# Three layer normalisations with a mean of two chunks taken early, squares added up on VectorE, and the last down-projection steps by outputs

### What does this kernel compute?

```python
def _layernorm(x, g, b):
    mu = jnp.mean(xf, -1, keepdims=True)
    var = jnp.mean(jnp.square(xf - mu), -1, keepdims=True)
    return ((xf - mu) * lax.rsqrt(var + EPS) * g + b)

# layer 0: recurrent mixer and dense feed-forward; layer 1: mLSTM mixer and mixture of 8 experts
x = _layernorm(ALPHA * x + mix, ln1_g[layer], ln1_b[layer])
ffn = _swiglu(x, w1, w3, w2)          # layer 1: _moe(x, ...), top 2 of 8 experts
x = _layernorm(ALPHA * x + ffn, ln2_g[layer], ln2_b[layer])
```

### What does the change do?

Three of the four normalisations (0, 1, 2) are rearranged; the last keeps its form.

- PE takes a rough mean from the first two chunks of R (a matrix of 1/256 on 128 partitions) while later outputs are being made. DVE puts it off ALPHA * X for the other six chunks, a pair at a time, before their outputs are added, and off the first two in place. Squares are taken of these values, and the variance is the mean square less the square of the remaining mean.
- DVE adds squares and values of the chunks up to 6, so that PE sums one chunk of squares beside the last one (for values too) in normalisations 0 and 2.
- The last two inputs of the dense down projection are done output by output.
- Gain and bias are both applied by ScalarE, the high part before the full one; DVE multiplies by the reciprocal deviation alone.
- By-input projections start each chunk with the high parts before the low parts are there.
- The state updates for samples 5 to 7 come behind normalisation 2 on DVE.

```diff
+        SQ_ORDER = [[2, 3, 0, 1, 4, 5, 6, 7], [2, 3, 4, 0, 1, 5, 6, 7], [2, 3, 0, 1, 4, 5, 6, 7]]
...
+        SCALE_PARTS = [(0, 1), (1, 2), (2, 4), (4, 6), (6, 8)]
...
+                        pe.matmul(out, whi[:, g % NSPLIT, w], hi[:, c, :], start=(c == 0), stop=False)
+                        pe.matmul(out, wlo[:, g % NSPLIT, w], hi[:, c, :], start=False, stop=False)
                     pe.wait_ge(xl_ready, KD * stage + c + 1)
-                    w = slice(c * P, (c + 1) * P)
-                    for g in range(first, last):
-                        mm = split_product(outs[g - first], whi[:, g % NSPLIT, w], wlo[:, g % NSPLIT, w], hi[:, c, :], lo[:, c, :],
-                                           c == 0, c == KD - 1)
+                    for g, out in zip(range(first, last), outs):
+                        mm = pe.matmul(out, whi[:, g % NSPLIT, w], lo[:, c, :], start=False, stop=(c == KD - 1))
                         if c == KD - 1:
                             done(mm)
...
+            def shift_sum(n):
+
+                pe.wait_ge(part_ready, 1)
+                wait_taken(pe, ("mix", n, 1))
+                for k in range(2):
+                    pe.wait_ge(r_ready, KD * n + k + 1)
+                    mm = pe.matmul(shift_bank(n)[:, 0:N], part[:], R[:, k, :], start=(k == 0), stop=(k == 1))
+                mm.then_inc(shift_ready, 1)
...
+            def open_square_sums(n):
+
+                pe.wait_ge(based, 3 * (n + 1))
+                pe.wait_ge(shifted, n + 1)
+                job(("var", n))
+
+            def out_projection(first, stage, n):
+
+                projection(first, first + 3, stage)
+                shift_sum(n)
+                projection(first + 3, first + KD - 1, stage)
+                g = first + KD - 1
+                out = job(tiles[g][2])[:, 0:N]
+                open_sums(n)
+                open_square_sums(n)
+                pe.wait_ge(low_ready, g + 1)
+                hi, lo = Xin[stage]
+                for i, c in enumerate(OUT0_ORDER if stage == 1 else range(KD)):
+                    w = slice(c * P, (c + 1) * P)
+                    mm = split_product(out, whi[:, g % NSPLIT, w], wlo[:, g % NSPLIT, w], hi[:, c, :], lo[:, c, :],
+                                       i == 0, i == KD - 1)
+                    if i == 5:
+                        pe.wait_ge(dsum_ready, n // 2 + 1)
+                        pe.matmul(bank[J[("mean", n)] % 8][:, 0:N], ones, SQ[:, 7, :], start=True, stop=False)
+                done(mm)
+                pe.wait_ge(sqsum_ready, n + 1)
+                pe.matmul(bank[J[("var", n)] % 8][:, 0:N], ones, SQ[:, 0, :], start=True, stop=False)
+                done(centred_sum(n, 7))
+                done(square_sum_of(n, 7, stop=True))
...
-            projection(TOUT0, T13, 1)
-            layernorm(0)
-
+            out_projection(TOUT0, 1, 0)
...
+            for j in range(KD):
+                w = slice(j * P, (j + 1) * P)
+                for f in range(FD - 2, FD):
+                    g = T2 + f
+                    mm = split_product(outs[j], whi[:, g % NSPLIT, w], wlo[:, g % NSPLIT, w], Xh[:, f % KD, :], Xl[:, f % KD, :],
+                                       False, f == FD - 1)
+                done(mm)
+                if j == 2:
+                    shift_sum(1)
+                if j == 6:
+                    open_sums(1)
+                    centred_sum(1, 2)
+                    centred_sum(1, 3)
+            centred_sum(1, 4)
+            centred_sum(1, 5)
+            centred_sum(1, 6)
+            done(centred_sum(1, 7))
+            open_square_sums(1)
+            square_sum_of(1, 6, start=True)
+            square_sum_of(1, 7)
+            pe.wait_ge(sqsum_ready, 2)
+            for k in range(2):
+                mm = pe.matmul(bank[J[("var", 1)] % 8][:, 0:N], ones, SQ[:, k, :], start=False, stop=(k == 1))
+            done(mm)
...
-            projection(TOUT1, NT, 4)
-            layernorm(2)
+            out_projection(TOUT1, 4, 2)
...
+            def deviation(n):
+
+                see(act, ("mean", n))
+                act.wait_ge(sqsum_ready, n + 1)
+                A_(SQ[:, 2, :], bank[J[("mean", n)] % 8][:, 0:N], ACT.Square, scale=1.0 / D).then_inc(meansq_ready, 1)
+                act.wait_ge(var_ready, n + 1)
+                own.settle(A_(nm[:], nm[:], ACT.Ln, bias=eps))
+                A_(nm[:], nm[:], ACT.Exp, scale=-0.5).then_inc(rstd_ready, 1)
+
+            def gained(n, k):
+
+                act.wait_ge(scaled, scaled_at(n, k))
+                gain, shift = vec_(LN_OF[n][0], k), vec_(LN_OF[n][1], k)
+                if n < 2:
+                    A_(Xh[:, k, :], R[:, k, :], ACT.Identity, scale=gain, bias=shift).then_inc(xh_ready, 1)
+                A_(X[:, k, :], R[:, k, :], ACT.Identity, scale=gain, bias=shift).then_inc(x_ready, 1)
+
+            def layernorm(n, g=None):
+
+                deviation(n)
+                for k in range(KD):
+                    gained(n, k)
+                    if k == 5 and n < 2:
+                        round_tile(g)
...
+            square(0, 2)
+            round_tile(TOUT0 + 3 + NSPLIT)
+            for k in (3, 0, 1):
+                square(0, k)
+            for i in range(4, KD - 1):
+                round_tile(TOUT0 + i + NSPLIT)
+                square(0, i)
+            nc.scalar.preload_act_table_set("natural_log_exp_and_others")
+            square(0, 7)
+            layernorm(0, T13 + 3)
...
+            def base(n, k):
+
+                dve.wait_ge(shift_ready, n + 1)
...
+                V.scalar_tensor_tensor(out=R[:, k:k + 2, :], in0=X[:, k:k + 2, :], scalar=ALPHA,
+                                       in1=bc(shift_bank(n)[:, 0:N].unsqueeze(1), [P, 2, N]),
+                                       op0=ALU.mult, op1=ALU.subtract).then_inc(based, 1)
+
+            def centred_residual(n, k):
+
+                dve.wait_ge(based, 3 * n + k // 2)
+                V.tensor_tensor(R[:, k, :], R[:, k, :], see(dve, ("mix", n, k))[:, 0:N], ALU.add).then_inc(r_ready, 1)
...
+            def first_squares(n):
+
+                dve.wait_ge(sq_ready, max(squares_at(n, k) for k in range(4)))
+                own.settle(V.tensor_tensor(SQ[:, 0:2, :], SQ[:, 0:2, :], SQ[:, 2:4, :], ALU.add))
+
+            def more_squares(n):
+
+                dve.wait_ge(sq_ready, squares_at(n, 5))
+                return V.tensor_tensor(SQ[:, 0:2, :], SQ[:, 0:2, :], SQ[:, 4:6, :], ALU.add)
+
+            def last_squares(n):
+
+                own.settle(V.tensor_tensor(SQ[:, 0, :], SQ[:, 0, :], SQ[:, 1, :], ALU.add))
+                dve.wait_ge(sq_ready, squares_at(n, 6))
+                V.tensor_tensor(SQ[:, 0, :], SQ[:, 0, :], SQ[:, 6, :], ALU.add).then_inc(sqsum_ready, 1)
+
+            def sum_to_fifth(n):
+
+                dve.wait_ge(r_ready, KD * n + 6)
+                own.settle(V.tensor_tensor(SQ[:, 6:8, :], R[:, 2:4, :], R[:, 4:6, :], ALU.add))
+                own.settle(V.tensor_tensor(SQ[:, 7, :], SQ[:, 6, :], SQ[:, 7, :], ALU.add))
+
+            def sum_to_sixth(n):
+
+                dve.wait_ge(r_ready, KD * n + 7)
+                V.tensor_tensor(SQ[:, 7, :], SQ[:, 7, :], R[:, 6, :], ALU.add).then_inc(dsum_ready, 1)
...
+            def layernorm(n, g=None):
+
+                see(dve, ("var", n))
+                dve.wait_ge(meansq_ready, n + 1)
+                V.scalar_tensor_tensor(out=nm[:], in0=bank[J[("var", n)] % 8][:, 0:N], scalar=1.0 / D, in1=SQ[:, 2, :],
+                                       op0=ALU.mult, op1=ALU.subtract).then_inc(var_ready, 1)
+                own.settle(V.tensor_scalar(SQ[:, 3, :], see(dve, ("mean", n))[:, 0:N], 1.0 / D, None, ALU.mult))
+                dve.nop().then_inc(freed(("mean", n)), 1)
+                dve.wait_ge(sq_ready, KD * (n + 1))
+                own.start(less_mean(n, 0))
+                dve.wait_ge(var_ready, n + 1)
+                dve.nop().then_inc(freed(("var", n)), 1)
+                own.start(less_mean(n, 2))
+                own.wait()
+                dve.wait_ge(rstd_ready, n + 1)
+                scale(n, 0)
+                scale(n, 1)
+                scale(n, 2)
+                if n < 2:
+                    rest_of_x(n, 0)
+                own.start(less_mean(n, 4))
+                if n < 2:
+                    rest_of_x(n, 1)
+                own.wait()
+                scale(n, 3)
+                if n < 2:
+                    rest_of_x(n, 2)
+                own.start(less_mean(n, 6))
+                if n < 2:
+                    rest_of_x(n, 3)
+                own.wait()
+                scale(n, 4)
+                if n < 2:
+                    rest_of_x(n, 4)
+                    rest_of_x(n, 5)
+                    rest_of_tiles(g, g + 1)
+                    rest_of_x(n, 6)
+                    rest_of_x(n, 7)
+
+            def out_tile(n, k, g=None, state=None):
+
+                if k < 2:
+                    residual(n, k)
                 else:
```

(159 more changed lines are left out.)

56 lines of the change are left out of this document (37 added, 19 removed).

### What does the profiler show before the change?

How to read it: one execution, slowest core, us unless ns; L and a number is a source line. 1 busy time by engine, 2 the same in 40 slices (tenths; PEclk the granted TensorE clock), 3 DMA queues, 4 the chain that set the end, 5 groups by cost and what they waited for, 6 DMA issues and landing times.

```text
span 1606.3 us, 24275 instructions
## 1 busy us (share of the span) xinstructions
PE 1520.6 (95%) x8501; PEld 1316.3 (82%) x8501; DVE 1274.2 (79%) x1566; ACT 1098.1 (68%) x1387; POOL 32.9 (2%) x45
## 2 busy tenths in 40 slices
PE   6999899998889858999999999999999999999996
PEld 6888899998778846888888888888888888888885
DVE  4634566655755666999999999999999999999995
ACT  5436544444745745788788788788788888878884
POOL 0000000000001110000000000000000000000000
PEclk9999999999989988999999999999999999999998
DMA  8431655553424636999999999999999999999991
GB/s 331 151 128 67 184 184 184 210 216 138 176 104 158 221 149 233 374 381 350 370 379 346 377 379 347 376 370 348 379 379 354 367 376 352 373 378 354 371 371 57
DMA packets 54591, 455.52 MB, mean 284 GB/s; under 512 B 6992, under 2 KB 7192, under 8 KB 22272
## 3 DMA queue, kind: packets, MB, share of 16 engines
q1 hardware_dynamic: 47888, 423.74, 69.1%
q0 software_dynamic: 4096, 21.07, 3.7%
q10 hardware_dynamic: 2544, 9.86, 1.6%
HBM read 444.03 MB, written 10.62 MB: 283 GB/s over the span
## 4 chain that ended last, share of the span: by engine, by line
PE 80%; issue 12%; DVE 3%; ACT 2%; DMA 1%; ACTq 0%; POOL 0%; DVEq 0%; SPq 0%; POOLq 0%
PE bank L555 24%; PE bank L556 24%; PE bank L557 24%; PE bank L1100 1%; PE bank L802 1%; DMA arena<-xrows,row_at 1%; PE bank L550 1%; PE bank L671 1%; DVE wlo L1721 1%; DMA ring<-in_w_in 1%; ACT whi L1200 1%; PE bank L807 0%; PE bank L1070 0%; DVE arena L2024 0%; PE bank L1063 0%
## 5 line engine op out<-in xcount | busy, mean ns | idle before, releaser
L2297 DVE TENSOR_TENSOR wlo<-ring,whi 128x1024 fp32r<-128x1024 f32 x672 | 808.2, 1223 | 56.7 <-ACT whi L1644 14.5
L1644 ACT ACTIVATE whi<-ring 128x1024 fp32r<-128x1024 f32 x672 | 712.4, 1065 | 184.3 <-PE bank L557 182.4
L555 PE MATMUL bank<-whi,high 128*128 128x512 f32 x1344 | 531.7, 396 | 1.4 <-DVE low L2379 1.4
L557 PE MATMUL bank<-whi,low 128*128 128x512 f32 x1344 | 524.9, 391 | 0.0
L556 PE MATMUL bank<-wlo,high 128*128 128x512 f32 x1344 | 524.3, 390 | 0.0
L555 PE MATMUL bank<-high,whi 128*128 128x264 f32 x1008 | 298.3, 296 | 28.8 <-DVE wlo L1721 12.8
L557 PEld LDWEIGHTS bank<-whi,low 128*128 128x128 f32 x1344 | 252.8, 188 | 53.5
L555 PEld LDWEIGHTS bank<-whi,high 128*128 128x128 f32 x1344 | 253.1, 188 | 53.0 <-DVE low L2379 1.8
L556 PEld LDWEIGHTS bank<-wlo,high 128*128 128x128 f32 x1344 | 253.3, 188 | 50.7
L556 PE MATMUL bank<-low,whi 128*128 128x264 f32 x1008 | 292.9, 291 | 0.0
L557 PE MATMUL bank<-high,wlo 128*128 128x264 f32 x1008 | 292.6, 290 | 0.0
(11 more groups left out here) (324 smaller groups left out, 969.2 us busy)
## 6 DMA issues: line engine op xcount, KB each, us to landing
ring<-in_w_moe SPq DMA_DIRECT2D x224, 1536.0 KB, 8.4
ring<-in_w_in SPq DMA_DIRECT2D x25, 1024.0 KB, 5.1
ring<-in_w SPq DMA_DIRECT2D x22, 1024.0 KB, 4.8
ring<-in_w SPq DMA_DIRECT2D x7, 1536.0 KB, 6.7
ring<-in_w_out SPq DMA_DIRECT2D x4, 1536.0 KB, 6.6
state<-in_state ACTq DMA_DIRECT2D x1, 4096.0 KB, 12.7
arena<-vrows POOLq DMA_DIRECT2D x8, 512.0 KB, 5.8
o_Cs<-state POOLq DMA_DIRECT2D x1, 4096.0 KB, 12.1
```

The lines of the kernel that those rows point to most:

```text
L555: pe.matmul(out, xh, wh, start=start, stop=False)
L557: return pe.matmul(out, xl, wh, start=False, stop=stop)
L1644: A_(whi[:, g % NSPLIT, :], ring[:, s % RING, (g % 3) * D:(g % 3 + 1) * D], ACT.Copy).then_inc(whi_ready, 1)
L2297: V.tensor_tensor(wlo[:, g % NSPLIT, :], ring[:, s % RING, (g % 3) * D:(g % 3 + 1) * D], whi[:, g % NSPLIT, :].bitcast(F32), ALU.subtract) ...
```

### How fast was the old version?

| what | value |
|---|---|
| median of three runs | 1603.55 us |
| profiled execution, its own time | 1608.27 us |
| span of its profile | 1606.3 us, 24275 instructions, granted clock 0.973 |
| busy in the span | PE 1520.6 us (95%), weight load 1316.3, DVE 1274.2 (79%), ScalarE 1098.1 (68%) |
| chain of waits that ended last | PE 80%, issue 12%, DVE 3%, ScalarE 2%, DMA 1% |
| 176 to 188 us (normalisation 0) | PE busy 7.69 of 12.00, granted clock 0.96 |
| 188 to 200 us | PE busy 12.00, granted clock 0.76 |
| 392 to 406 us (normalisation 1) | PE busy 9.70 of 14.00, granted clock 0.87 |
| 425 to 450 us | PE busy 19.05 of 25.00, DVE 21.84 |
| 566 to 580 us (normalisation 2) | PE busy 8.37 of 14.00, DVE 9.80 |
| 612 to 1423 us (experts) | PE busy 811.00 of 811.00, granted clock 1.00 |

### What happened to the run time?

Run time stayed within half a per cent, down by 0.43%.

| | before | changed |
|---|---|---|
| median | 1604.1 us | 1597.6 us |
| ratio to before | | 0.9957, interval 0.9939 to 0.9975 |
| profiled execution | 1608.27 us, span 1606.3 | 1596.4 us, span 1594.3 |

What follows compares the result with a forecast made beforehand. TensorE was taken to bound the kernel up to each of the first three normalisations, a strict chain behind; gains of 4, 9 and 5 us sum to 18, so 1603.5 less 18 is 1585.5 us, 1578 to 1594 in 8 of 10 cases.

Steps and rivals of the forecast that it cites:

- price of the early work: Output projections and down steps ahead of normalisations: 3 us of stops and added products in the first and third, none named in the second.
- a strict chain: Behind TensorE's last product at each of three normalisations: residual, sums, centring, squares, Ln, Exp, scaling; 11.8, 16.5, 13.1 us before.
- The forecast's own counter-case: Last output steps: late DVE stops TensorE 8 us at each of three, clock falls longer, about 1612 us; slower by over 0.5%: 0.03.
- First normalisation, forecast gain 4 us: Normalisation 0: about 4.7 us of 11.8 stay, freeing 7 us, less 3 us for stops and added products.
- The 3 us for stops and added products: First normalisation: 2 us for TensorE's two stops for DVE, 1 us for the added shift and sum products.
- The idle time behind: First normalisation: the old chain from the last sum to the next product stays, 2.96 us idle.
- Second, forecast gain 9 us: Normalisation 1: residuals run beside TensorE; about 7.5 of 16.5 us stay, with a 1.23 us tile split before the variance.
- Third, forecast gain 5 us: Normalisation 2: three state updates leave the 13.1 us chain; about 5.5 us stay, and the first's stops return, 3 us.
- at the price of DVE coming later to the routing: Behind normalisation 2: cost of taking three state updates out of the chain; no size given.
- the expert loop gives nothing back: Expert loop behind the third normalisation: untouched, and nothing should give the gained time back.

### Why the forecast of 18 us was too high

**The main cause.** VectorE became the limit in the last steps of each rearranged projection, and TensorE got sum products of its own there. The tail, from the start of the last product to the next projection, shrank by 21.8 us in all, where the forecast had about 23.6. But the projections grew by 12.6 us, where it had 6, and 3.1 us more were lost behind them, where it had nothing. 6.1 us stay, and the medians say 6.5 (1604.1 to 1597.6 us). The step that failed is this price of the early work: 3 us, nothing and 3 us were put on the three projections, and they cost 3.4, 3.2 and 6.0.

| normalisation | tail, last to next product | stretch up to the last product | behind | net |
|---|---|---|---|---|
| 0 | 11.95 to 6.20 | 23.61 to 26.97 | | -2.4 |
| 1 | 16.76 to 8.40 | 200.94 to 204.18 | +0.8 | -4.3 |
| 2 | 13.27 to 5.62 | 25.26 to 31.22 | +2.3 | +0.6 |

**What bounds the kernel there.** The forecast began with TensorE as the bound up to each normalisation and a strict chain behind it. That was so before: TensorE was busy for all 25.38 us of the third output projection. It did not stay so. After the change VectorE works from 169.82 to 177.68 us with no wait that the profile shows, and TensorE waits for it ahead of the last output (1.54 us) and ahead of the square sum (0.73 us). With the square sum's bank opened behind the last output's products, so that TensorE's wait moved there, the time stayed (ratio to before 0.9965, the changed kernel's 0.9957), and the square sum began as late as before (27.91 against 27.98 us after the projection's start). So it is VectorE's list and not TensorE's order. Whether another order of VectorE's own list, with the last pair ahead of the tile split and the sum of values, would help was not tried. Of the 12.6 us, TensorE's stops for VectorE are 5.5 (1.54, 1.06 and 2.88); most of the rest are the sum products added ahead of the last product (an estimate from the starts around them: 1.3, 1.9 and 1.7 us) and about 1 us of lower clock in the third. The forecast's own counter-case, stops of 8 us and 1612 us, had the right engine but stops that long did not come.

**First normalisation, forecast gain 4 us, measured 2.4.** The 3 us for stops and added products were right (3.4). The tail was put at 4.7 us and is 6.2. Residual, square and one sum product were put at about 1.2 us of it, and 2.6 us pass from the last product to the end of the sums: the square sum starts 0.7 us late, and three sum products stand there (1.6 us). The idle time behind was put at 2.96 us and 0.5 for the variance step; it is 3.58, and two centring steps on VectorE (1.33 us) end it, 0.8 us after the deviation is ready.

**Second, forecast gain 9 us, measured 5.1, less 0.8 behind.** The forecast let the residuals run beside TensorE at no cost, and this was a mistake. Eight residuals, three pairs and the first two chunks keep VectorE from 380.20 to 388.81 us, 8.6 us (1.33 of them a wait for the rough mean) for products that took 5.8 us before, and it starts late because a 1.2 us tile split stands ahead. The stretch up to the last product grew by 3.2 us: 1.06 us of waiting for VectorE and about 1.9 us for four sum products on TensorE. With that split left out 1.3 us came back (212.6 to 211.3 us from exit to exit). The tail was put at 7.5 us and is 8.4. The 0.8 us behind are in the by-input projection. ScalarE now applies gain and bias in two instructions per chunk, 1.00 us a chunk, where VectorE set 0.81 us before, and it rounds a weight tile between the sixth and the seventh chunk; that this makes the 0.8 us is read from the rows and was not tested.

**Third, forecast gain 5 us, measured a loss of 0.6.** The tail was put at 5.5 us and is 5.6. But 3 us were reckoned for stops as in the first, and the projection grew by 6.0, since VectorE also has two state updates of 1.67 us in the same two steps: without these the stop ahead of the last output was 1.2 instead of 2.9 us, the projection grew by 3.0 us, and the router started 2.6 us earlier. And three updates were taken out of the chain "at the price of DVE coming later to the routing", priced at nothing. In the old normalisation they had not been free either, as ScalarE's last step to the deviation and VectorE's first scaling show in the kernel before:

```profile
575.93 0.42 ACT L1386 ACTIVATE nm<-nm 128x264 f32<-128x264 f32 x1
```

```profile
578.40 1.71 DVE L1972 SCALAR_TENSOR_TENSOR R<-R,vec,nm 128x264 f32<-128x264 f32 x4 [0.29 <-DVE state L2167]
```

The deviation was ready at 576.35, and the updates held the scaling up until 578.40, 2.05 us. Behind the normalisation they hold up ScalarE's token copies, which wait for the last of them, and the products for the ranks come 2.3 us later against the router. So the move gained nothing: what it took out of the tail it put behind. With the three updates left out altogether the stretch from router to experts was 3.9 us shorter (2.25 us of waiting, the rest from TensorE's clock), and the kernel took 1592.5 us (ratio 0.9921). With the whole third normalisation put back into its old form the kernel took 1597.1 us, ratio 0.9957, the same as with the new form.

**Was the adding on VectorE a mistake?** No: with TensorE summing every chunk itself the stops shrank (1.54 to 0.34 us, 2.88 to 1.68 us), but the kernel took 1604.6 us, ratio 1.0002. Of the forecast's other steps, that the expert loop gives nothing back held: it differs by 0.8 us in two profiles.

**Lengths of single instructions.** The Trainium skill, "VectorE: DVE Perf Modes", section "The TRN2 errata", gives (N+151)/0.96 ns for an f32 tensor_tensor. For 528 elements that is an estimate of 0.707 us; the trace has 0.70 to 0.71. By that formula an estimated 0.157 us of each is fixed, and the changed kernel has 25 VectorE instructions more than before. The Trainium skill, "ScalarE: Activation LUTs", section "What ACT_TABLE_LOAD costs", says that each per-partition operand adds about 93 ns to an ACTIVATE and that back-to-back ones overlap by as much. The trace agrees: 0.52 us with a bias alone, 0.59 to 0.61 with gain and bias, and the next starts after 0.50.

### What carries over to other kernels?

A chain that waits for its last input can be shortened by doing the sums early, but the early work lands on an engine in steps whose length is set by another; add up that engine's list for the last two or three steps, tiles and side work included, and the products that the other engine gets for it, before counting the gain. Side work inside a chain costs what of it ends after the engine's waits (2.05 of 5.5 us here); moved behind the chain it has another price (2.3 us here), and who waits for its semaphore must be looked up, before the difference is counted. When two profiles of a program differ by more than the medians, cut both at the same instructions and count only the stretches that changed.

### What did the runs show of the hardware that was not expected?

The stretch from normalisation 1's exit to the third output projection is the same code in the changed kernel and all six variants, yet took 134.0 to 137.6 us, with granted clocks of 0.94 to 0.91. Its window in the run without the state updates of samples 5 to 7, and in the run with the square sum's bank opened behind the last output:

```profile
397.79:531.83 134.04, 120.45 (x853) 107.40 (x853) 88.68 (x183) 81.64 (x180) 8.35 (x15) 0.94 0.48 171
```

```profile
396.60:534.16 137.56, 124.02 (x853) 110.34 (x853) 88.75 (x183) 81.57 (x180) 8.36 (x15) 0.91 0.47 167
```

VectorE's and ScalarE's busy times are equal to 0.1 us, TensorE's is 3.6 us longer, all of the difference. A gain of a few microseconds elsewhere can be hidden or doubled by such a stretch.

A stop can also cost after it ends. In the changed kernel TensorE stood for 2.88 us ahead of its last output; its products ran on at the full pace (2.4 GHz) at first and at half of it (1.2 GHz) from 556.80 us on, 1.4 us after the restart:

```profile
555.40 0.36 PE L572 MATMUL bank<-high,whi 128*128 128x264 f32 x1 [2.88 <-issue]
...
556.80 0.40 PE L574 MATMUL bank<-high,wlo 128*128 128x264 f32 x1
556.99 0.42 PE L572 MATMUL bank<-high,whi 128*128 128x264 f32 x1
```

Products start 0.12 us apart at first and 0.22 apart later. Ten of them and a sum product ran so before the clock rose, about 1.5 us on top of the stop. But the fall does not belong to the stop as such. With one tile split of normalisation 1 left out TensorE stood for 2.89 us at the same place, and the 18 products up to its next wait stayed 0.12 us apart; so they did behind stops of 1.21 and 1.68 us in two other runs. What decides it is not shown here.
